# VectorE takes nine of the 64 key multiplies of a paged attention, and five more steps move into the input GEMM

## The chip, the core and the metric

The kernel runs on one core of a Trainium2 chip. The metric is the device time of one execution in microseconds; the median of three runs of the kernel before is 3681.46 us (3681.22 to 3682.97).

## The reference, cut to what matters

One inference step of a two-layer decoder trunk, for a prompt of 1024 tokens and for a sample group of 8 rows of one token each, with the same weights. The change lies in layer 0, in the forgetting attention of the sample group, on its scores against the paged key cache:

```
q, k, v, logf, u = x_sample @ w_in_ab               # 8 heads of 64 for q, k, v; q scaled by 64 ** -0.5
K = cache_fox_k[page_table]                         # per row 16 pages of 128 keys x (8 heads x 64)
sc[b, h, key] = sum_d q[b, h, d] * K[b, key, h, d]  # then + sums of logf, softmax over 2049 keys, times V
```

There are 8 x 16 = 128 pages of keys, each 128 x 512 numbers of 4 bytes (256 KB).

## The kernel before, in words

The kernel writes out the program of each engine by hand; each engine goes through its own list in order, and semaphores tie the lists together. No planner is involved. Prompt and sample tokens share every GEMM: 1032 columns. A weight tile is 128 columns of a weight matrix, 8 blocks of 128 x 128. ScalarE makes its high half (`split_hi`, L311) when TensorE is done with the tile before the last, VectorE its low half (`split_lo`, L315), and TensorE makes 72 products per tile (L330). Tiles alternate between two sets of buffers (`s` = 0 and 1), so a split works one tile ahead of TensorE. ScalarE empties the sums (L666).

The input GEMM of layer 0 has 16 such tiles: four for the queries (`ab_q`), eight for keys and values (`ab_kv`), four for the pooling channels (`ab_u`). Once the sample queries are stored (`q_d`), the key pages can be worked on. A key *step* `u` is two pages (64 steps):

- SP, in `sp_ab_in`, waits until step u-4 is reduced (`pages_used`), then loads both pages into slot u % 4 of `kpage`, each with a page number that it reads from `page_idx` (L1106, L619). Every 8 steps it loads a row of queries for all partitions (`qb`, L617). After the steps in `TILE_AFTER` it also loads a weight tile (L298). At step `NEW_SCORES_AT` + 4 it waits for two small stores and loads `lf_new` and `sc_new`.
- GpSimd, in `pool_keys` (L1122), multiplies the slot by the query row in place (L1127).
- VectorE, in `dve_keys` (L1130), reduces the products over each head's 64 numbers into `sc` (L1133) and frees the slot.

VectorE's list in `dve_ab_in`: a split, then as many steps as `KEYS_IN` says for the slot behind that split, eleven slots, the last behind the first split for the output projection. Two slots begin with copies of suffix sums (L1150, L1151). Ahead of slot 7 stand the gate sums (`dve_gate_sums`, L795 to L799), the split, and the sums over later pages (L1158, L1160). Behind the last slot come `dve_state_sums` and `dve_pool` (L881 to L893), then `dve_keys_beside_naturals`: the other steps, with `dve_new_scores` (L871, L872) ahead of step `NEW_SCORES_AT` = `KEYS_AB` + 8.

Meanwhile TensorE and ScalarE turn keys and values to their natural layout and store them (`pe_naturals`, `act_naturals`, L818, L840, L845). ScalarE then waits for `new_scores`, stores it (L2764), loads two rows `cb` of sums of logf (L972) and only then copies and scales for the causal pooling (`act_pool`, L943, L949, L953, with TensorE's L910 to L937). The prompt's attention begins behind that (`pe_scores`, L1004). Ahead of step 60 GpSimd makes eight masks from `cb` (`pool_mask`, L994).

Of the kernel before, what the change touches and what calls it, by code (L numbers as in the profile page):

```python
# [24 lines left out]
ALU = mybir.AluOpType  # L25
# [6 lines left out]
P = 128  # L32
# [13 lines left out]
FW = FH * FD  # L46
PAGE, NPG = 128, 16
# [14 lines left out]
def hybrid_step(nc, A, O):  # L62

    with ExitStack() as ctx:
        sems = {}

        def sem(name):
            if name not in sems:
                sems[name] = ctx.enter_context(nc.semaphore(name))
            return sems[name]  # L70

        def sb(name, shape, dt=F32, at=None):
            return (at or ctx).enter_context(nc.sbuf_tensor(name, shape, dt))
# [8 lines left out]
        kpage = sb("kpage", [P, 4, 2, FW])  # L82
        qb = sb("qb", [P, 2, FW])
# [184 lines left out]
        def step(name):  # L268
            return next(names.index(name) + 1 for names in STEPS.values() if name in names)
# [24 lines left out]
        def load_tile(sp, s, g, src):  # L294

            sp.wait_ge(hi_ready, 2 * g - 1 + s)
            sp.wait_ge(lo_ready, 2 * g - 1 + s)
            sp.dma_start(raw_w[:, s], src).then_inc(w_loaded[s], 16)  # L298
# [82 lines left out]
        def chain(eng, name):  # L381

            s, n = sem(name + "_chain"), chains.setdefault(name, [0])

            def then(ins):
                n[0] += 1
                ins.then_inc(s, 1)
                eng.wait_ge(s, n[0])
            return then
# [204 lines left out]
        def ab_tile(name, c):  # L594

            if name == "ab_out":
                return kview(A["w_out_ab"][0])[:, :, P * c:P * (c + 1)]
            c0 = AB_COL[name] + P * c
            return win_ab[:, :, c0:c0 + P]

        def sp_ab_in(sp):
            for i in (("ab_q", 1), ("ab_kv", 0), ("ab_kv", 1)):
                for s in range(2):
                    load_tile(sp, s, G0[i[0]] + i[1], ab_tile(i[0], 2 * i[1] + s))
            sp.wait_ge(pe_steps, step("gate_turned"))
            sp.dma_start(w_pl[:], A["w_pool"][0].rearrange("g c e -> c g e")).then_inc(sem("w_pool_in"), 16)
            sp.wait_ge(sem("pages_in"), 32)
            sp.wait_ge(sem("x_back"), 16)
            sp.wait_ge(sem("xs_lo"), DC)
            sp.wait_ge(sem("q_stored"), 16)  # L610
            tiles_left = [(name, i, s) for name, i in (("ab_kv", 2), ("ab_kv", 3), ("ab_u", 0), ("ab_u", 1), ("ab_out", 0)) for s in range(2)]
            for u in range(N_STEP):
                b, slot = u // (NPG // 2), u % 4
                if u >= 4:
                    sp.wait_ge(pages_used, u - 3)
                if u % (NPG // 2) == 0:
                    sp.dma_start(qb[:, b % 2], q_d[b:b + 1, :].to_broadcast([P, FW])).then_inc(sem(f"q_row_loaded{b % 2}"), 16)  # L617
                for e in range(2):
                    sp.dma_start(kpage[:, slot, e], A["cache_fox_k"][0, ds(page(sp, 2 * u + e), 1)].rearrange("a t h d -> (a t) (h d)")  # L619
                                 ).then_inc(page_loaded[slot], 16)  # L620
                if u in TILE_AFTER:
                    name, i, s = tiles_left.pop(0)
                    load_tile(sp, s, G0[name] + i, ab_tile(name, 2 * i + s))
                if u == NEW_SCORES_AT + 4:
                    sp.wait_ge(sem("q_stored"), 32)
                    sp.wait_ge(sem("lf_stored"), 48)
                    sp.dma_start(lf_new[:], O["fox_logf_sample"].rearrange("a b t h -> a (b t h)").to_broadcast([P, DECB * FH])).then_inc(sem("new_in"), 16)
                    sp.dma_start(sc_new[:], ks_d.rearrange("b h -> (b h)").unsqueeze(0)).then_inc(sem("new_in"), 16)
                if u == 7:
                    sp.wait_ge(pe_steps, step("lfT_ready"))  # L630
                    sp.dma_start(kst[0:DECB * PBUF, 0, :],
                                 A["state_pool"][0].rearrange("b t c -> (b t) c")).then_inc(sem("w_pool_in"), 16)
                    sp.dma_start(O["pool_state_sample"][0, :, 0:PBUF - 1, :], A["state_pool"][0, :, 1:PBUF, :]).then_inc(sem("stored"), 16)
# [51 lines left out]
        def dve_ab_in(dve):  # L685
# [3 lines left out]
            for g in range(G0["ab_kv"], G1["ab_u"]):  # L689
                if g == G0["ab_u"]:  # L690
                    dve_gate_sums(dve)
                for s in range(2):
# [10 lines left out]
                    if g > G0["ab_kv"] or s:  # L703
                        for _ in range(KEYS_IN[2 * (g - G0["ab_kv"]) + s - 1]):
                            dve_keys(dve, u)
# [155 lines left out]
        def dve_keys_beside_naturals(dve):  # L861
            for u in range(KEYS_AB, N_STEP):
                if u == NEW_SCORES_AT:
                    dve_new_scores(dve)
                dve_keys(dve, u)

        def dve_new_scores(dve):

            then = chain(dve, "dve")
            dve.wait_ge(act_steps, step("s_nat_ready"))  # L870
            then(dve.tensor_tensor(s_qk[:], q_row[:], s_nat[:, 0], ALU.mult))  # L871
            dve.tensor_reduce(tiny[0:DECB, 8:8 + FH], s_qk[:].rearrange("b (h d) -> b h d", h=FH),  # L872
                              AX.X, ALU.add).then_inc(dve_steps, mark("new_scores"))
# [217 lines left out]
        page_loaded = [sem(f"page_loaded{slot}") for slot in range(4)]  # L1091
        pages_used = sem("pages_used")
        N_STEP = DECB * NPG // 2
        KEYS_IN = (3, 4, 5, 4, 5, 4, 5, 4, 4, 5, 4)
        KEYS_AB = sum(KEYS_IN)
        TILE_AFTER = [3] + [sum(KEYS_IN[:n]) + 4 for n in range(1, 10)]
        NEW_SCORES_AT = KEYS_AB + NT
        VALUES_FROM = 4
        N_GROUP = N_STEP // 2

        def value_groups(p):

            return [m for m in range(N_GROUP) if VALUES_FROM + m * (N_PAIR - 1 - VALUES_FROM) // (N_GROUP - 1) == p]

        def page(sp, j):
            return sp.value_load(page_idx[0:1, j:j + 1], min_val=0, max_val=NPHYS - 1)  # L1106

        def sp_pages(sp):
# [10 lines left out]
            sp.wait_ge(sem("pT_ready"), 2 * N_PAIR)  # L1119
            sp.dma_start(x[:, 0:4], x_d[:, 0:4]).then_inc(sem("x_back"), 16)  # L1120

        def pool_keys(pool, u):  # L1122

            b, slot = u // (NPG // 2), u % 4
            pool.wait_ge(page_loaded[slot], 32 * (u // 4 + 1))
            pool.wait_ge(sem(f"q_row_loaded{b % 2}"), 16 * (b // 2 + 1))
            pool.tensor_tensor(kpage[:, slot], kpage[:, slot], qb[:, b % 2].unsqueeze(1).to_broadcast([P, 2, FW]),  # L1127
                               ALU.mult).then_inc(sem("keys_multiplied"), 1)

        def dve_keys(dve, u):  # L1130
            b, g, slot = u // (NPG // 2), 2 * (u % (NPG // 2)), u % 4
            dve.wait_ge(sem("keys_multiplied"), u + 1)
            dve.tensor_reduce(sc[:, b, :, g:g + 2].rearrange("p h g -> p g h"),  # L1133
                              kpage[:, slot].rearrange("p g (h d) -> p g h d", h=FH), AX.X,
                              ALU.add).then_inc(pages_used, 1)
# [174 lines left out]
        def pool_attention(pool):  # L1310
            for u in range(N_STEP):
                if u == N_STEP - 4:
                    for n in range(8):
                        pool_mask(pool, n)
                pool_keys(pool, u)
            for p in range(N_PAIR):
                for n in range(2 * p + 8, min(2 * p + 10, N_ATT)):
                    pool_mask(pool, n)
                if p == 0:
                    pool_own(pool)  # L1320
                    pool_sample_max(pool)
                if p == 2:
                    pool_sample_sum(pool)
# [1355 lines left out]
        def _(sp):  # L2679
            sp_setup(sp)  # L2680
            sp_ab_in(sp)
            wo = square(A["w_out_ab"][0])
            sp_pages(sp)
# [176 lines left out]
```

## Time and profile before

| | |
|---|---|
| median of three runs | 3681.46 us |
| profiled execution | 3681.19 us |
| its span | 3679.4 us |
| TensorE products busy | 3342.7 us, 91% |
| VectorE busy | 1434.3 us, 39% |
| ScalarE busy | 1023.9 us, 28% |
| GpSimd busy | 341.4 us, 9% |
| key multiplies on GpSimd (L1127) | 64, 157.4 us |
| key reductions on VectorE (L1133) | 64, 77.3 us |

Busy times are sums over the whole span; what the change touches lies between 116 us (first key multiply) and 314.3 us (last key reduction). Shares of a span say little about such a stretch, so the rows below are of the stretch itself.

### The profile page before, as it was taken

What the parts mean: (1) busy time and instruction counts of PE and PEld (TensorE: products, weight loads), DVE (VectorE), ACT (ScalarE), POOL (GpSimd) and SP (SyncE); (2) the same over time, 40 slices, a digit from 0 to 9 for tenths busy, and PEclk for the clock granted to TensorE, in tenths of its full rate; (3) what the DMA queues carried; (4) which work ended last, traced back from release to release, by engine and by line L of the source; (5) the groups of instructions that cost most, each with busy time, mean ns of one, the idle gap of its engine ahead of it and who ended that gap; (6) DMA issues with size and microseconds to landing.
All of it is one profiled execution on the core that took longest, in us unless ns stands there. A gap on an engine that the chain in (4) does not pass through costs nothing.

```text
span 3679.4 us, 54475 instructions
## 1 busy us (share of the span) xinstructions
PE 3342.7 (91%) x21318; PEld 3152.9 (86%) x21318; DVE 1434.3 (39%) x2140; ACT 1023.9 (28%) x1411; POOL 341.4 (9%) x255
## 2 busy tenths in 40 slices
PE   7986889799899999999899955797999899999997
PEld 5974458798899999999889944796989899999996
DVE  1465553615442212213504456856154422122126
ACT  2123452514231111112423335435132411111112
POOL 1674111000100000001000020010001000000001
PEclk8997999999999999999999987899999999999998
DMA  4674751425111111111221114422261111111112
GB/s 134 193 238 159 240 168 40 120 67 208 46 36 49 47 46 46 46 46 40 61 77 55 57 54 155 132 69 86 74 235 40 35 49 47 46 46 46 46 39 59
DMA packets 366887, 319.90 MB, mean 87 GB/s; under 512 B 19696, under 2 KB 308897, under 8 KB 366227
## 3 DMA queue, kind: packets, MB, share of 16 engines
q1 hardware_dynamic: 346671, 295.66, 25.7%
q10 hardware_dynamic: 19940, 21.96, 1.8%
q8 instruction: 82, 1.34, 0.1%
q0 software_dynamic: 144, 0.52, 0.0%
q14 instruction: 50, 0.41, 0.0%
HBM read 287.69 MB, written 30.74 MB: 87 GB/s over the span
## 4 chain that ended last, share of the span: by engine, by line
PE 78%; DVE 8%; issue 4%; ACT 3%; DMA 3%; POOL 2%; SPq 1%; ACTq 0%; DVEq 0%; POOLq 0%
PE ps L330 65%; POOL kpage L1127 2%; PE ps L1731 2%; PE ps L345 1%; PE ps L1467 1%; DVE spl_w L315 1%; PE ps L1709 1%; PE ps L722 1%; PE ps L1057 1%; SPq L1106 1%; PE ps L1077 1%; ACT x L1526 1%; DVE x L1512 1%; DMA vpage<-in_cache_fox_v 1%; PE ps L1004 1%
## 5 line engine op out<-in xcount | busy, mean ns | idle before, releaser
L330 PE MATMUL ps<-xs,spl_w 128*128 128x344 f32 x12456 | 1986.8, 322 | 31.9 <-DVE spl_w L315 13.4
L330 PEld LDWEIGHTS ps<-xs,spl_w 128*128 128x128 f32 x12456 | 1980.9, 189 | 34.5 <-issue 19.2
L315 DVE TENSOR_TENSOR spl_w<-raw_w,spl_w 128x1024 fp32r<-128x1024 f32 x268 | 337.5, 1259 | 750.0 <-ACT spl_w L311 746.0
L330 PE MATMUL ps<-hs,spl_w 128*128 128x344 f32 x3168 | 500.6, 320 | 0.0
L330 PEld LDWEIGHTS ps<-hs,spl_w 128*128 128x128 f32 x3168 | 499.8, 188 | 0.0
L311 ACT CAST spl_w<-raw_w 128x1024 fp32r<-128x1024 f32 x268 | 279.4, 1043 | 352.3 <-PE ps L330 333.5
L1947 DVE TENSOR_TENSOR sum_x<-sq,ps 128x1032 f32<-128x1032 f32 x44 | 54.1, 1230 | 351.5 <-PE ps L330 351.5
L1931 ACT CAST hs<-sum_x 128x1032 f32 (+1 forms) x44 | 46.4, 1055 | 472.1 <-DVE sum_x L1947 472.1
L1451 POOL MEMSET sum_x<- 128x1032 f32 x6 | 5.8, 960 | 1737.0 <-DVE hs L1949 1438.1
L1127 POOL TENSOR_TENSOR kpage<-kpage,qb 128x1024 f32<-128x1024 f32 x64 | 157.4, 2486 | 77.5 <-DMA kpage<-in_cache_fox_k 77.5
L1417 DVE SCALAR_TENSOR_TENSOR x<-x,ps 128x1032 f32 (+1 forms) x48 | 59.0, 1228 | 263.8 <-PE ps L330 263.8
L1435 ACT ACTIVATE sq<-x 128x1032 f32 (+1 forms) x48 | 51.3, 1068 | 394.8 <-DVE x L1417 224.1
L1927 ACT ACTIVATE sq<-ps 128x1032 f32<-128x1032 f32 x44 | 45.5, 1033 | 339.4 <-PE ps L330 334.7
L1458 POOL TENSOR_TENSOR sum_x<-sum_x,x 128x1032 f32<-128x1032 f32 x42 | 101.9, 2427 | 345.7 <-DVE x L1417 151.3
L330 PE MATMUL ps<-mem_s,spl_w 128*128 128x256 f32 x768 | 102.2, 290 | 28.7 <-DVE spl_w L315 16.4
L330 PEld LDWEIGHTS ps<-mem_s,spl_w 128*128 128x128 f32 x768 | 96.4, 194 | 35.6 <-DVE spl_w L315 19.4
L1426 DVE TENSOR_TENSOR sum_sq<-sum_sq,sq 128x1032 f32<-128x1032 f32 x42 | 94.3, 2244 | 62.7 <-ACT sq L1435 62.7
L345 PE MATMUL ps<-xs,spl_w 128*128 128x344 f32 x432 | 77.0, 343 | 36.9 <-DVE xs L1530 36.9
L1419 DVE TENSOR_TENSOR x<-x,ps 128x1032 f32 (+1 forms) x32 | 39.3, 1230 | 179.0 <-PE ps L330 179.0
L345 PEld LDWEIGHTS ps<-xs,spl_w 128*128 128x128 f32 x432 | 75.3, 207 | 39.5 <-issue 38.0
L1133 DVE TENSOR_REDUCE sc<-kpage 128x16 f32<-128x1024 f32 x64 | 77.3, 1217 | 65.3 <-POOL kpage L1127 65.2
L1949 DVE TENSOR_TENSOR hs<-sum_x,hs 128x1032 f32 (+1 forms) x44 | 54.3, 1234 | 66.2 <-ACT hs L1931 66.2
(393 smaller groups left out, 2872.1 us busy)
## 6 DMA issues: line engine op xcount, KB each, us to landing
kpage<-in_cache_fox_k SPq DMA_DIRECT2D x128, 256.0 KB, 3.4
vpage<-in_cache_fox_v SPq DMA_DIRECT2D x128, 256.0 KB, 2.9
raw_w<-in_w_gate SPq DMA_DIRECT2D x44, 512.0 KB, 3.7
raw_w<-in_w_up SPq DMA_DIRECT2D x44, 512.0 KB, 3.7
mkv<-in_cache_mem_k SPq DMA_DIRECT2D x16, 1024.0 KB, 8.4
raw_w<-in_w_down SPq DMA_DIRECT2D x32, 512.0 KB, 3.7
raw_w<-in_w_in_cd SPq DMA_DIRECT2D x28, 512.0 KB, 3.6
spill_d<-acc ACTq DMA_DIRECT2D x16, 516.0 KB, 2.7
```

The costliest lines, as they stand in the source:

```text
L311: act.copy(spl_w[:, s, 0], raw_w[:, s]).then_inc(hi_ready, 1)
L315: dve.tensor_tensor(spl_w[:, s, 1], raw_w[:, s], spl_w[:, s, 0].bitcast(F32), ALU.subtract).then_inc(lo_ready, 1)
L330: mm = pe.matmul(ps[:, 3 * s + t, 0:width], spl_w[:, s, a, k], part[:, k, width * t:width * (t + 1)], start=(k == 0 and step == 0), stop=( ...
L345: mm = pe.matmul(ps_set[s][:, t], spl_w[:, s, a, k], act_in[:, b, k, TB * t:TB * (t + 1)], start=(k == 0 and step == 0), stop=(k == DC - 1 ...
L1127: pool.tensor_tensor(kpage[:, slot], kpage[:, slot], qb[:, b % 2].unsqueeze(1).to_broadcast([P, 2, FW]), ALU.mult).then_inc(sem("keys_mult ...
L1133: dve.tensor_reduce(sc[:, b, :, g:g + 2].rearrange("p h g -> p g h"), kpage[:, slot].rearrange("p g (h d) -> p g h d", h=FH), AX.X, ALU.ad ...
L1417: ins = dve.scalar_tensor_tensor(out=xm, in0=xm, scalar=ALPHA, in1=ps_set[s], op0=ALU.mult, op1=ALU.add)
L1426: dve.tensor_tensor(sum_sq[:], sum_sq[:], sq[:], ALU.add).then_inc(sem("sq_used"), 1)
L1458: pool.tensor_tensor(sum_x[:], sum_x[:], chunk(x, 2 * i + s), ALU.add).then_inc(sem("sum_x_ready"), 1)
L1731: mm = pe.matmul(xo_ps[:, 2 * h + dc], mem_n[:, a, MD * h + P * dc:MD * h + P * (dc + 1)], pTx[:, i % 2, 2 * h + a], start=(a == 0), stop= ...
L1947: dve.tensor_tensor(blocks(sum_x[:]), blocks(sq[:]), ps_set[1], ALU.mult).then_inc(set_free[1], 1)
L1949: dve.tensor_tensor(hs[:, 1, ds(i, 1)].rearrange("p a n -> p (a n)"), sum_x[:], hs[:, 0, ds(i, 1)].bitcast(F32).rearrange("p a n -> p (a n)"),
```

## The change

`KEYS_IN` becomes 3, 5, 5, 5, 5, 5, 5, 4, 5, 5, 5: 52 of the 64 steps stand in VectorE's list of the input GEMM, where 47 stood. `NEW_SCORES_AT` follows from it: 60, before 55. `TILE_AFTER` follows too. The last step of each slot of five (steps 7, 12, 17, 22, 27, 32, 41, 46 and 51) is multiplied by VectorE itself, right ahead of its own reduction of that step; GpSimd leaves it out, and VectorE's waits for GpSimd count GpSimd's steps alone. The loads that stood at step `NEW_SCORES_AT` + 4 = 59 now stand at the last step, 63.

```diff
-                if u == NEW_SCORES_AT + 4:
+                if u == min(NEW_SCORES_AT + 4, N_STEP - 1):
...
-        KEYS_IN = (3, 4, 5, 4, 5, 4, 5, 4, 4, 5, 4)
+        KEYS_IN = (3, 5, 5, 5, 5, 5, 5, 4, 5, 5, 5)
...
+        ON_VECTOR = [sum(KEYS_IN[:n + 1]) - 1 for n in range(len(KEYS_IN)) if KEYS_IN[n] == 5]
...
+        def multiply_keys(engine, u):
+            b, slot = u // (NPG // 2), u % 4
+            engine.wait_ge(page_loaded[slot], 32 * (u // 4 + 1))
+            engine.wait_ge(sem(f"q_row_loaded{b % 2}"), 16 * (b // 2 + 1))
+            return engine.tensor_tensor(kpage[:, slot], kpage[:, slot], qb[:, b % 2].unsqueeze(1).to_broadcast([P, 2, FW]), ALU.mult)
...
         def pool_keys(pool, u):
...
+            if u not in ON_VECTOR:
+                multiply_keys(pool, u).then_inc(sem("keys_multiplied"), 1)
 
         def dve_keys(dve, u):
             b, g, slot = u // (NPG // 2), 2 * (u % (NPG // 2)), u % 4
-            dve.wait_ge(sem("keys_multiplied"), u + 1)
+            if u in ON_VECTOR:
+                chain(dve, "dve")(multiply_keys(dve, u))
+            dve.wait_ge(sem("keys_multiplied"), sum(v not in ON_VECTOR for v in range(u + 1)))
```

## Rows read from the trace of the kernel before

**Rows 1.** The page: busy us of each engine, share of the span, instructions.
```profile
PE 3342.7 (91%) x21318; PEld 3152.9 (86%) x21318; DVE 1434.3 (39%) x2140; ACT 1023.9 (28%) x1411; POOL 341.4 (9%) x255
```
**Rows 2.** The chain of waits, 90 to 420 us, shares by line.
```profile
by line: POOL kpage L1127 19.2%; issue 17.0%; PE ps L330 10.8%; SPq L1106 4.3%; PE ps L925 3.3%; PE ps L1057 3.2%; DMA kpage<-in_cache_fox_k 3.1%; PE ps L1004 2.8%; DVE gates L798 2.7%; PE ps L1077 2.7%; PE ps L1220 2.3%; DVE sc L1133 2.1%;
```
**Rows 3.** Waits, 116 to 320 us: total us, times, longest.
```profile
POOL kpage L1127 <- DMA kpage<-in_cache_fox_k: 77.5, 21, 41.9
...
ACT u_nat L943 <- issue: 8.7, 1, 8.7
...
PE ps L330 <- DVE spl_w L315: 6.5, 2, 6.0
```
**Rows 4.** Timeline of TensorE: start, us; idle before and what ended it.
```profile
127.93 22.96 PE L330 MATMUL ps<-xs,spl_w 128*128 128x344 f32 x144
...
176.72 23.08 PE L330 MATMUL ps<-xs,spl_w 128*128 128x344 f32 x144
...
217.58 24.35 PE L330 MATMUL ps<-xs,spl_w 128*128 128x344 f32 x144 [5.97 <-DVE spl_w L315]
242.46 11.63 PE L330 MATMUL ps<-xs,spl_w 128*128 128x344 f32 x72 [0.54 <-DVE spl_w L315]
```
**Rows 5.** Timelines of VectorE and GpSimd; L315 in 128 to 254 us (ns).
```profile
192.96 3.22 DVE L315 TENSOR_TENSOR spl_w<-raw_w,spl_w 128x1024 fp32r<-128x1024 f32 x1
...
207.06 9.03 DVE L798 TENSOR_TENSOR gates<-gates 128x8 f32<-128x8 f32 x6
...
217.44 3.85 DVE L1158 TENSOR_TENSOR lf_pg<-lf_pg 128x64 f32<-128x64 f32 x15
...
206.33 9.34 POOL L1127 TENSOR_TENSOR kpage<-kpage,qb 128x1024 f32<-128x1024 f32 x4 [0.81 <-DMA kpage<-in_cache_fox_k]
...
302.13 1.69 POOL L994 TENSOR_TENSOR cbd_too<-cb,future 128x128 f32<-128x128 f32 x4
...
L315 DVE TENSOR_TENSOR spl_w<-raw_w,spl_w x10: 1217/2276/3222, 129.8 to 253.4; 128x1024 fp32r<-128x1024 f32 x10
```
**Rows 6.** Timelines of ScalarE and VectorE ahead of pooling, and TensorE's first scores.
```profile
283.08 0.32 ACTq L859 DMA_DIRECT2D out_pool_state_sample<-s_nat  x1
287.44 1.68 DVE L871 TENSOR_TENSOR s_qk<-q_row,s_nat 8x512 f32<-8x512 f32 x1
291.05 1.93 ACT L943 COPY u_nat<-ps 128x1024 f32<-128x1024 f32 x2 [8.71 <-issue]
313.10 1.22 DVE L1133 TENSOR_REDUCE sc<-kpage 128x16 f32<-128x1024 f32 x1 [1.09 <-POOL kpage L1127]
316.96 0.80 PE L1004 MATMUL ps<-proj 64*128 64x128 f32 x4 [1.04 <-ACT proj L953]
```
**Rows 7.** Timeline of SP's DMA issues.
```profile
140.92 8.02 SPq L619 DMA_DIRECT2D kpage<-in_cache_fox_k  x8
...
227.15 7.99 SPq L619 DMA_DIRECT2D kpage<-in_cache_fox_k  x8
235.25 0.39 SPq L298 DMA_DIRECT2D raw_w<-in_w_out_ab  x1
236.41 1.42 SPq L619 DMA_DIRECT2D kpage<-in_cache_fox_k  x2
```
**Rows 8.** 139 to 206 us: L1127, L1133 (ns min/median/max), page landing, SP's waits.
```profile
L1127 POOL TENSOR_TENSOR kpage<-kpage,qb x23: 2367/2397/3403, 141.0 to 203.1; 128x1024 f32<-128x1024 f32 x23
L1133 DVE TENSOR_REDUCE sc<-kpage x23: 1205/1221/1224, 144.4 to 205.5; 128x16 f32<-128x1024 f32 x23
...
kpage<-in_cache_fox_k SPq DMA_DIRECT2D x49, 256.0 KB, 3.3
...
SPq L1106 <- DVE sc L1133: 4.2, 5, 2.0
SPq L617 <- DVE sc L1133: 2.1, 1, 2.1
```
**Rows 9.** Windows: length, busy us (x) of PE, PEld, DVE, ACT, POOL; clock, DMA, GB/s.
```profile
254.00:290.00 36.00, 21.41 (x118) 16.06 (x116) 21.56 (x25) 12.54 (x20) 30.99 (x14) 0.72 0.97 322
```

More of the change, by code:

```diff
@@ L1120, in sp_pages @@
             sp.dma_start(x[:, 0:4], x_d[:, 0:4]).then_inc(sem("x_back"), 16)
-        def pool_keys(pool, u):
[L1124 to L1128, printed above, removed]
+        def multiply_keys(engine, u):
[3 more added lines that the diff above has]
+            return engine.tensor_tensor(kpage[:, slot], kpage[:, slot], qb[:, b % 2].unsqueeze(1).to_broadcast([P, 2, FW]), ALU.mult)
+        def pool_keys(pool, u):
+            if u not in ON_VECTOR:
+                multiply_keys(pool, u).then_inc(sem("keys_multiplied"), 1)
         def dve_keys(dve, u):
             b, g, slot = u // (NPG // 2), 2 * (u % (NPG // 2)), u % 4
-            dve.wait_ge(sem("keys_multiplied"), u + 1)
+            if u in ON_VECTOR:
+                chain(dve, "dve")(multiply_keys(dve, u))
+            dve.wait_ge(sem("keys_multiplied"), sum(v not in ON_VECTOR for v in range(u + 1)))
             dve.tensor_reduce(sc[:, b, :, g:g + 2].rearrange("p h g -> p g h"),
```

## The prediction

> **What bounds the kernel now.** I read the page first: TensorE is busy nearly throughout, VectorE and GpSimd little [rows 1]. That is an average; the change touches only 116 to 315 us. So next came the chain of waits over 90 to 420 us: its largest piece is GpSimd's key multiply L1127, with more than TensorE's products L330 [rows 2]. The waits of 116 to 320 us then name who stands still: GpSimd 77.5 us for key pages (41.9 of it before the first), TensorE 6.5 us in two places for split weights, and ScalarE 8.7 us before the copy L943 [rows 3].
>
> Two stages have different ends. In the input GEMM a tile takes TensorE 11.54 us (23.08 for 144 matmuls, two tiles); six tiles with the small products between them took 71.9 us (127.93 to 199.80), 11.98 a slot [rows 4]. VectorE must deliver each tile's low half before the tile ahead of it is done, but stands in an order written out: split, then the slot's key steps. It is late once by 5.97 us, behind the gate sums, and once by 0.54 [rows 4, 5]. Beside the natural-layout turns TensorE is half idle, and the end is set by `new_scores`: ScalarE waits for it before it loads `cb` and starts the pooling copies. ScalarE issued its last store before that at 283.1 us, VectorE reached L871 at 287.44, behind twelve key steps after the last split, and u_nat follows at 291.05; from there TensorE and ScalarE go one after the other to the first scores L1004 at 316.96 [rows 6]. The last reduction ended at 314.3 (313.10 + 1.22), ahead of that, and VectorE's first work on scores needs L1004 [rows 6]. So the nine steps behind `new_scores` end nowhere on the path.
>
> **What supplies a key step.** Four rows, all near one another:
> - SP: page loads follow each other at 1.09 us (eight in 7.99), 2.18 a step; a weight tile or a query row between them pushes the next load by 0.5 (the eight end at 235.14, so the last began at 234.8; tile at 235.25; next load at 236.41, 1.6 and not 1.1 behind) [rows 7].
> - GpSimd: median 2.40 us [rows 8].
> - The ring of four pages: load u waits for reduction u-4; then 0.7 to the first issue, 1.1 to the second, 3.3 to landing, 2.4 multiply, 1.2 reduce = 8.7 us for four steps, 2.18 a step [rows 7, 8].
> - VectorE operations with two operands in SBUF stand behind GpSimd's running multiply: the split is 1.22 us at its shortest, 2.28 in the median, 3.22 at its longest, the six tiny gate sums took 9.03 us beside GpSimd and the fifteen sums L1158 after it had stopped 3.85; the reduction stays at 1.22 [rows 5, 8].
>
> In 139 to 206 us SP waited only 6.3 us (4.2 and 2.1), and GpSimd worked 23 steps of 2.4 (55 of 67) [rows 8]. SP, GpSimd and the ring are all nearly full; taking a fifth of GpSimd's work away leaves the other two.
>
> **The change part by part.**
> *Order.* Slots go from 3,4,5,4,5,4,5,4,4,5,4 to 3,5,5,5,5,5,5,4,5,5,5. Ahead of the gate sums stand 33 steps and not 30, from there to the split of the last GEMM tile 9 and not 8, then 5 as before, behind the last split and ahead of `new_scores` 13 (5 + 8) and not 12 (4 + 8), and behind it 4 and not 9. So at three points in a row VectorE's list grows, by 3, 1 and 1 step, and the five steps leave the one part that ends nowhere: their leaving gains nothing.
>
> *Multiplies on VectorE.* Nine leave GpSimd (9 x 2.4 = 21.6 us of it) and cost VectorE between 1.2 us (GpSimd idle, shortest split) and 3.4 (behind a multiply, longest split) [rows 5, 8]. I take 1.2, since SP's pace leaves GpSimd idle just where the fifth page is multiplied. Below nothing: a vector step saves 1.2 of the multiply's latency when nothing else holds it.
>
> *Walk up to the gate sums.* With the four rows above I went through the steps from u=8 (first load 140.92, as before [rows 7]; up to there nothing changes but step 7, whose page is in by 141.0, when GpSimd begins it now, and is then reduced before the next split). A load starts 2.18 after the last (0.5 more past a tile or query row), not before reduction u-4 + 0.7; it lands 4.4 later; GpSimd takes 2.4; a split waits for the running multiply. The reduction that closes a slot, and the end of the split behind it, come out at: u=12 158.9, split 161.3; u=17 172.1, split 175.2; u=22 186.0, split 188.4; u=27 199.2, split 202.3 (196.2 in the trace of before: 192.96 + 3.22); u=32 213.1 (in the trace the gate sums' first wait begins at 207.06, so +6.3 with the copies ahead of it). A slot of five thus takes 13.8 us, 2.75 a step, against TensorE's 11.98. The slack of VectorE is used up: TensorE ends tiles at 188.3 and 199.8 [rows 4], so the third split is just in time and it waits 2.5 us for the fourth (before: none). Checked on the kernel before, the same rules put the split that began at 192.96 at 196.3.
>
> *Gate sums.* As before four pages (33 to 36) stand for GpSimd while they run, and each of the first four sums waits for one of its multiplies: GpSimd runs to about 221.5 (before 215.67), the split ends at 223.6 and not 217.5 (TensorE starts at 217.58 [rows 4]): +6.1. This includes the 2.5 just named. Bounds: 3 us less if VectorE gets the first sums in ahead of GpSimd's page 33, 2.4 more if one more page collides.
>
> *Slot 8.* Five steps and not four between the splits for the last two tiles; with one query row more in SP's list, the later split ends at 251.0 (before 242.4, as TensorE's start at 242.46 shows), TensorE needs it at 241.9 + 6.1 = 248.0, so it waits 3.0 and not 0.54: +2.5. The GEMM ends 8.6 later, the split behind it as well (264.2; the last split of before starts at 253.4 and takes 2.3, 255.7).
>
> *Up to `new_scores`.* One step more, multiplied and reduced by VectorE: 1.2 + 1.2 = +2.4; at the pace of this stage (12 steps in 31.8 us, 2.65 a step, from 255.6 to 287.4) the price is nearly the same. DMA is at 97% there and its traffic to this point is not smaller [rows 9]. `new_scores` at 287.4 + 8.6 + 2.4 = 298.4, +11.0. ScalarE's stores would be done at 283.1 + 8.6 = 291.7, so it waits for this.
>
> *After it.* The 25.9 us of ScalarE and TensorE up to 316.96 (291.05 to 316.96) hold nothing of the change. GpSimd makes the masks before step 60 still, now with four steps and not nine behind `new_scores`; masks 3.3 (four take 1.69, there are eight [rows 5]), four steps 9.6, one reduction 1.2 and up to 10 us for `cb` to land make 24 against 29.5 us (287.44 to 316.96): covered, but were the cover gone each us would count. The load of lf_new moves to step 63, behind the last page, with 20 us to spare. Later stages only move.
>
> *Sum:* 6.1 + 2.5 + 2.4 = 11.0. The profiled execution took 3681.19 us (span 3679.4 and 1.8 around it), the median of the runs is 3681.46, 0.3 more. 3681.2 + 11 = 3692.
>
> The trace shows a page load's issue at 1.09 us beside 3.3 to landing [rows 7, 8]. The Trainium skill (DMA: Bandwidth & Descriptors, Issuing engines are not separate DMA queues) calls the time for initiating a DMA "usually small relative to the DMA itself"; by that SP would set no pace here and the first rival below would hold, by the row it does not.
> The spread of the split (1.22 to 3.22) shows two-operand work queueing behind GpSimd [rows 5]. The Trainium skill (SBUF — State Buffer, Who interferes with whom) states that a VectorE instruction with two SBUF inputs and a GpSimd instruction that reads SBUF exclude each other for the whole instruction; the new multiply is one, and by this rule it cannot be 1.2 wherever GpSimd is at work; where three meet it that way, the sum is that of rival C.
>
> **The rivals.**
> *A: the slots hold.* The vector multiply makes five steps fit into 11.98 us (2.39 a step; SP alone would need 5 x 2.18 + 0.8 = 11.7). Then the gate part is unchanged and only slot 8 (0 to 2.5) and the step more (2.4) remain: 3681.2 + 2.4 to 4.9 = 3684 to 3686. For it: SP's bare 11.7. Against: the ring's 2.18 leaves nothing for the split and the suffix copies that stand ahead of a reduction.
> *B: faster.* GpSimd, relieved of 21.6 us, is idle at the gate sums and the splits; from a slot pace under 11.98 us on, VectorE comes early. Then 6.5 us of TensorE's waits go, and 13 steps at 2.3 with 2.9 of small work take 32.8 and not 34.0 (253.4 to 287.4), -1.2: 3681.2 - 7.7 = 3673.5. Against: four pages always stand ready at the gate sums, since the ring refills while VectorE is away [rows 5].
> *C: the multiplies collide.* If three of the vector multiplies ahead of the gate sums wait out a GpSimd step, 3 x 2.4 = 7 more: 3699.
>
> **How the numbers follow.** Forecast 0.49 (own range 3687 to 3697), A 0.27, B 0.14, C 0.10. About 0.2%, 7.4 us, is what a measurement of this kernel can tell from no change: slower means over 3688.8, faster under 3674.1. Slower: C and the forecast without the 0.04 of it below that line, 0.55. Faster: B without 0.02 that fall short, 0.12. Same: the rest, 0.33. The range 3677 to 3699 leaves out B and half of C, 0.17 or so.
>
> **What would show it.** Slots of five near 13.8 us between splits; SP waiting little; TensorE waiting for L315 about 15 us (before 6.5); vector multiplies mostly 1.2 us; L871 near 298 us and L943 three and a half us behind it; the last reduction well ahead of L1004 near 328. It is wrong if slots of five take 12 us or less, if the gate sums take under 5 us, or if L1004 comes no later than 320.

## The result, and the profile after

Median 3695.41 us over eight runs (3690.97 to 3701.48), the kernel before 3683.1 (3681.22 to 3686.18) over eight: ratio 1.0033, interval 1.0024 to 1.0043, or 12.3 us of 3683. The change makes the kernel slower, by about what was forecast (11).

The profiled execution (span 3689.2 us) entered the loop of the GEMM (the first 144 matmuls of L330) at 101.46 us, that of before at 104.32, for reasons that lie ahead of everything changed. So 2.86 is added to a time of after wherever it is set beside one of before, and "from the loop's start" is used for the experiments.

Timeline of TensorE, after; the answers to [rows 4]:
```profile
125.07 22.96 PE L330 MATMUL ps<-xs,spl_w 128*128 128x344 f32 x144
...
173.86 23.08 PE L330 MATMUL ps<-xs,spl_w 128*128 128x344 f32 x144
...
199.13 13.16 PE L330 MATMUL ps<-xs,spl_w 128*128 128x344 f32 x72 [1.80 <-DVE spl_w L315]
221.11 25.48 PE L330 MATMUL ps<-xs,spl_w 128*128 128x344 f32 x144 [8.82 <-DVE spl_w L315]
249.35 13.16 PE L330 MATMUL ps<-xs,spl_w 128*128 128x344 f32 x72 [2.76 <-DVE spl_w L315]
```
Three waits for a split where there were two, 13.4 us in all for 6.5, and slow tiles behind them: 13.16 us behind the first and the third, where an undisturbed tile takes 11.6, and 25.48 for the two tiles behind the second (24.35 before, 23.08 undisturbed).

Timeline of VectorE, after, from the last step ahead of the gate sums to the new scores (the answers to [rows 5, 6]); then L1127 and L315 as in [rows 8] and [rows 5], from 136 to 210 and from 128 to 262 us:
```profile
207.18 1.22 DVE L1127 TENSOR_TENSOR kpage<-kpage,qb 128x1024 f32<-128x1024 f32 x1
208.43 1.22 DVE L1138 TENSOR_REDUCE sc<-kpage 128x16 f32<-128x1024 f32 x1
209.56 0.21 DVE L795 COPY gates<-ps 128x64 f32<-128x64 f32 x1
...
209.94 9.69 DVE L798 TENSOR_TENSOR gates<-gates 128x8 f32<-128x8 f32 x6
...
219.84 1.22 DVE L315 TENSOR_TENSOR spl_w<-raw_w,spl_w 128x1024 fp32r<-128x1024 f32 x1
...
246.10 3.19 DVE L315 TENSOR_TENSOR spl_w<-raw_w,spl_w 128x1024 fp32r<-128x1024 f32 x1
...
259.78 3.14 DVE L315 TENSOR_TENSOR spl_w<-raw_w,spl_w 128x1024 fp32r<-128x1024 f32 x1
...
298.50 0.67 DVE L871 TENSOR_TENSOR s_qk<-q_row,s_nat 8x512 f32<-8x512 f32 x1
...
L1127 POOL TENSOR_TENSOR kpage<-kpage,qb x21: 2371/2402/3391, 142.5 to 209.9; 128x1024 f32<-128x1024 f32 x21
L1127 DVE TENSOR_TENSOR kpage<-kpage,qb x6: 1214/1216/1226, 137.0 to 207.2; 128x1024 f32<-128x1024 f32 x6
...
L315 DVE TENSOR_TENSOR spl_w<-raw_w,spl_w x10: 1216/1408/3193, 126.9 to 259.8; 128x1024 fp32r<-128x1024 f32 x10
```
The gate sums (from their copies L795 on) are reached at 212.4 on the clock of before (209.56 + 2.86) and not at 206.7, and take 9.69 for 9.03. All six vector multiplies of this stretch last 1.22.

ScalarE and TensorE behind the new scores:
```profile
289.29 0.32 ACTq L859 DMA_DIRECT2D out_pool_state_sample<-s_nat  x1
...
301.10 1.93 ACT L943 COPY u_nat<-ps 128x1024 f32<-128x1024 f32 x2 [12.54 <-issue]
...
326.80 0.49 PE L1004 MATMUL ps<-proj 64*128 64x128 f32 x4 [1.04 <-ACT proj L953]
```
ScalarE now stands 12.5 us for the new scores, 8.7 before [rows 3]. L1004 begins 12.7 us later (326.80 + 2.86 against 316.96), and the output projection 13.0 later; what follows takes as long as before. The last key reduction ends at 321.5, 5 us ahead of L1004, and VectorE then waits 4.5 us for it.

### The profile page after: what moved, and what is told of

Its sections match the earlier page's. It is cut to its first block, busy times and chain, and to the rows that moved or that the text cites. A ratio compares the mean times of both kernels' runs of the same rounds, so it can differ in the third digit from the quotient of the medians.

```text
span 3689.2 us, 54484 instructions
## 1 busy us (share of the span) xinstructions
PE 3337.7 (90%) x21318; PEld 3150.2 (85%) x21318; DVE 1441.3 (39%) x2149; ACT 1024.0 (28%) x1411; POOL 320.9 (9%) x246
## 4 chain that ended last, share of the span: by engine, by line
PE 77%; DVE 8%; issue 5%; DMA 3%; ACT 3%; POOL 2%; SPq 1%; DVEq 0%; ACTq 0%; POOLq 0%
PE ps L330 65%; PE ps L1736 2%; POOL kpage L1127 2%; PE ps L1472 1%; DVE spl_w L315 1%; PE ps L1714 1%; PE ps L722 1%; PE ps L1057 1%; DVE x L1517 1%; PE ps L1077 1%; PE ps L345 1%; DMA vpage<-in_cache_fox_v 1%; PE ps L1004 1%; SPq L1107 1%; PE ps L1225 1%
## 5 line engine op out<-in xcount | busy, mean ns | idle before, releaser
L330 PE MATMUL ps<-xs,spl_w 128*128 128x344 f32 x12456 | 1990.2, 322 | 38.8 <-DVE spl_w L315 20.3
L330 PEld LDWEIGHTS ps<-xs,spl_w 128*128 128x128 f32 x12456 | 1984.3, 190 | 41.6 <-DVE spl_w L315 22.1
L315 DVE TENSOR_TENSOR spl_w<-raw_w,spl_w 128x1024 fp32r<-128x1024 f32 x268 | 335.3, 1251 | 742.4 <-ACT spl_w L311 738.4
L330 PE MATMUL ps<-hs,spl_w 128*128 128x344 f32 x3168 | 500.6, 320 | 0.0
L330 PEld LDWEIGHTS ps<-hs,spl_w 128*128 128x128 f32 x3168 | 499.8, 188 | 0.0
L1127 POOL TENSOR_TENSOR kpage<-kpage,qb 128x1024 f32<-128x1024 f32 x55 | 136.9, 2518 | 97.7 <-DMA kpage<-in_cache_fox_k 97.7
L330 PE MATMUL ps<-mem_s,spl_w 128*128 128x256 f32 x768 | 102.2, 290 | 28.7 <-DVE spl_w L315 16.5
L330 PEld LDWEIGHTS ps<-mem_s,spl_w 128*128 128x128 f32 x768 | 96.3, 194 | 35.6 <-DVE spl_w L315 19.5
```

The source lines that it names most:

```text
L315: dve.tensor_tensor(spl_w[:, s, 1], raw_w[:, s], spl_w[:, s, 0].bitcast(F32), ALU.subtract).then_inc(lo_ready, 1)
L330: mm = pe.matmul(ps[:, 3 * s + t, 0:width], spl_w[:, s, a, k], part[:, k, width * t:width * (t + 1)], start=(k == 0 and step == 0), stop=( ...
L1127: return engine.tensor_tensor(kpage[:, slot], kpage[:, slot], qb[:, b % 2].unsqueeze(1).to_broadcast([P, 2, FW]), ALU.mult)
```

## The experiments

All were timed in five rounds beside the kernel before, except half pages (one) and the last (three). The slot in the table is the mean of four: from the split ahead of slot 3 to the copies L795 ahead of the gate sums, 20 steps (18 in the old order). Some kernels are alike up to the gate sums, and so show how far a slot strays between executions: 13.5, 13.8 and 13.6 (changed, k3, k8), 12.6, 12.8 and 12.6 (before, k5, k9), 13.7 and 13.5 (k10, k11). A difference of 0.3 us in a slot says nothing. Waits for splits are TensorE's, in the profiled execution. "Projection" is the start of the output projection from the loop's start, less the 429.1 us of the kernel before; it is of one execution, and strays from the timed ratio by some us, most in all-on-GpSimd and fixed pages (5 and 6).

| kernel | ratio to before, interval | slot, us | waits for splits, us | projection |
|---|---|---|---|---|
| before | | 12.6 | 6.5 | 0 |
| changed | 1.0033 (1.0024 to 1.0043) | 13.5 | 13.4 | +13.0 |
| k1 all on GpSimd | 1.0031 (1.002 to 1.0043) | 14.2 | 16.8 | +16.9 |
| k2 old order, nine on VectorE | 1.0006 (0.9996 to 1.0015) | 12.7 | 8.5 | -0.4 |
| k3 new scores at 55 | 1.0009 (1.0 to 1.0018) | 13.8 | 16.6 | +3.7 |
| k4 fixed pages | 1.0009 (1.0001 to 1.0018) | 13.4 | 16.8 | +9.7 |
| k5 old order, new scores at 53 | 0.9996 (0.9987 to 1.0005) | 12.8 | 6.3 | +0.7 |
| k7 half pages | 1.0003 (0.9993 to 1.0012) | 13.0 | 9.2 | +3.1 |
| k8 gate steps on VectorE | 1.0015 (1.0007 to 1.0024) | 13.6 | 7.2 | +6.3 |
| k9 old order, gate steps, 53 | 0.9991 (0.9983 to 1.0) | 12.6 | 3.0 | -1.4 |
| k10 two of five on VectorE | 1.0045 (1.0031 to 1.0059) | 13.7 | 15.9 | +16.1 |
| k11 = k10 + gate steps, 55 | 0.9992 (0.9982 to 1.0002) | 13.5 | 8.3 | -3.6 |
| k12 old order, two a slot, gate steps, 53 | 0.9988 (0.9978 to 0.9999) | 12.8 | 4.4 | -4.9 |
| k13 = k10 + half pages | 0.9995 (0.9985 to 1.0004) | 12.6 | 5.6 | -0.7 |

**k1: the order without the vector multiplies.** Edit to the changed kernel:
```diff
-        ON_VECTOR = [sum(KEYS_IN[:n + 1]) - 1 for n in range(len(KEYS_IN)) if KEYS_IN[n] == 5]
+        ON_VECTOR = []
```


> The changed kernel's order (52 steps in the GEMM's list, new scores at step 60) with all 64 multiplies left on GpSimd. My theory (the order costs, the vector multiply pays a little back): a slot of five is five multiplies of 2.4 us plus the wait of one split, about 15 us against the 13.9 us of the changed kernel, so the gate sums start some 4 us later still and the time is 3698 to 3704 us. Rival (the multiply on VectorE is what costs, by colliding with GpSimd): without it the time falls, to the kernel before or at most 3690.

Measured 3697.87 us beside 3685.48 of the kernel before. The ratio cannot be told from the changed kernel's: without the vector multiplies the time did not fall, so the rival falls and the order is what costs. What the multiplies pay back is small. The copies ahead of the gate sums, in k1, k3 and k8 (the last two are the changed kernel up to there):
```profile
215.79 0.22 DVE L795 COPY gates<-ps 128x64 f32<-128x64 f32 x1
...
214.21 0.21 DVE L795 COPY gates<-ps 128x64 f32<-128x64 f32 x1
...
209.99 0.22 DVE L795 COPY gates<-ps 128x64 f32<-128x64 f32 x1
```
From the loop's start that is 112.5 us in k1 (215.79 - 103.29), 111.0 in k3 and 107.9 in k8; in the changed kernel it is 108.1, before 102.4. So k1 comes latest, by 1.5 to 4.6 us. The slot was 14.2 us, less than the 15 expected.

**k2: the vector multiplies without the order.**
```diff
-        KEYS_IN = (3, 5, 5, 5, 5, 5, 5, 4, 5, 5, 5)
+        KEYS_IN = (3, 4, 5, 4, 5, 4, 5, 4, 4, 5, 4)
...
+        ON_VECTOR = [sum(KEYS_IN[:n + 1]) - 1 for n in (1, 2, 3, 4, 5, 6, 8, 9, 10)]
```


> The order of the kernel before (47 steps, new scores at 55), with the last step of nine slots multiplied by VectorE. My theory: the supply gets a little quicker, TensorE's waits of 6.5 us shrink by 1 to 4 us and new scores come 2 to 5 us earlier: 3677 to 3681 us. Rival (the vector multiplies are the cost): slower than before by 5 us or more, 3688 or above.

3687.87 beside 3685.48, no difference clear of noise. Neither theory: the wait at the gate sums shrank from 5.97 to 5.11, the one in slot 8 grew from 0.54 to 3.43. The slot stayed at 12.7. The multiplies neither cost nor bring anything that can be measured.

**k3: the new scores ahead of step 55.**
```diff
-        NEW_SCORES_AT = KEYS_AB + NT
+        NEW_SCORES_AT = 55
```


> The changed kernel with the new scores back ahead of step 55. My theory: the chain to attention goes over the new scores; ScalarE's last store is issued 9 us before VectorE reaches them, so about 8 us come back, first scores that much earlier, 3686 to 3689 us. Rival (only the stretched GEMM counts, and what ends behind it is the supply of keys): no difference, 3695.

3688.24 beside 3685.48: 1.0009, against 1.0033 of the changed kernel, so about 9 us come back, as expected, although TensorE waited more for splits in the profiled run (16.6 us). TensorE's first scores begin 212.6 us from the loop's start (before 212.6, changed 225.3). That is more than the wait alone: the pooling itself is faster. Windows over pooling, first of the changed kernel, then of this one (length, busy us of PE, PEld, DVE, ACT, POOL, then TensorE's clock, DMA share, GB/s):
```profile
301.00:327.00 26.00, 23.79 (x171) 23.73 (x172) 6.22 (x6) 9.37 (x13) 12.62 (x12) 0.79 0.47 142
```
```profile
294.00:316.00 22.00, 20.96 (x189) 20.90 (x188) 8.60 (x8) 9.46 (x13) 20.34 (x16) 0.99 0.73 218
```
From L943 to L1004 the changed kernel takes 25.7 us at a clock of 0.79 in the mean, after TensorE had stood for ScalarE (8.3 us ahead of L922); this one 21.5 at 0.99, with no stand of TensorE ahead of L922. Of the 12.7 us by which the first scores come earlier, 8.6 are the copy L943 and 4.2 the pooling behind it. The kernel before pools as slowly as the changed one: 25.9 us, and from 291 to 317 us the clock is 0.79, after a stand of 4.4 us. So the slow pooling is not a cost of the change; it is what k3 wins beyond the wait. At the output projection 3.7 us of delay are left.

**k4 and k7: what supplies the pages.** k4 leaves out the look-up of the page numbers and takes the key pages in fixed order; k7 also leaves out half of each row from step 4 on. Both attend to the wrong keys; multiplies and reductions are as many and as long as before.
```diff
-  sp.dma_start(kpage[:, slot, e], A["cache_fox_k"][0, ds(page(sp, 2 * u + e), 1)]...
+  sp.dma_start(kpage[:, slot, e], A["cache_fox_k"][0, 2 * u + e:2 * u + e + 1]...                     # k4
...
+  W = FW if u < 4 else FW // 2
+  sp.dma_start(kpage[:, slot, e, 0:W], A["cache_fox_k"][0, 2 * u + e:2 * u + e + 1, :, 0:W // FD]...  # k7
```


> The changed kernel, but the key pages are taken in the order 0, 1, 2, ... with addresses known in advance, so the look-up in the page table is left out for the keys (the values still use it). SP then reads no register for a page load. My theory (SP's 1.09 us for a load holds the supply, directly and in the ring's latency): loads are issued 0.4 us apart, slots of five fall from 13.9 to about 12.2 us, TensorE's waits shrink to the gate part, 3680 to 3686 us. Rival (the latency of landing, the DMA engines or VectorE's own list hold the slot): slots stay above 13.3 us and the time within 3 us of 3695.

The slot stayed at 13.4 us and TensorE waited 16.8: my theory of SP fell. SP waited for reductions instead; its waits from 139 to 206 us, first of the changed kernel, then of k4:
```profile
SPq L1107 <- DVE sc L1138: 6.1, 5, 2.0
SPq L617 <- DVE sc L1138: 1.2, 1, 1.2
```
```profile
SPq L619 <- DVE sc L1138: 33.4, 18, 6.9
SPq L617 <- DVE sc L1138: 6.7, 3, 3.8
```
The landing got longer (median 4.2 us for 3.4 between 150 and 206 us). The time fell to 1.0009, more than the slot explains and more than its own trace bears out (+9.7 us); that is left open.

> The changed kernel with key pages taken in fixed order (no page table look-up for the keys) and, from step 4 on, only the first half of each page's row loaded: half the bytes of the keys. The order of the lists, the multiplies and the reductions stay. My theory now (the slot of five is held by the ring of four pages: landing under load, multiply, reduction): landing falls from 4.2 us to under 3, slots of five fall from 13.5 to below 12.3 us, and TensorE's waits outside the gate part go. Rival (the lists of GpSimd and VectorE themselves hold it): slots stay above 13 us.

Landing 2.9 us as expected, but the slot 13.0: the theory wanted it below 12.3. Half the bytes brought 0.4 us a slot against k4, little more than a slot strays.

**k10 and k13: two of five on VectorE, alone and with half pages.**
```diff
-        ON_VECTOR = [sum(KEYS_IN[:n + 1]) - 1 for n in range(len(KEYS_IN)) if KEYS_IN[n] == 5]
+        starts = [sum(KEYS_IN[:n]) for n in range(len(KEYS_IN))]
+        ON_VECTOR = sorted({a + d for a, k in zip(starts, KEYS_IN) if k == 5 for d in (1, k - 1)})
```


> The changed kernel, but VectorE multiplies two of the five steps of a slot (the second and the last) and not one. My theory now (GpSimd's multiplies and VectorE's two-operand work do not overlap, so a slot costs at least their sum: before 4.5 x 2.4 + 1.2 = 12.0, with all on GpSimd 5 x 2.4 + 1.2 = 13.2, changed 4 x 2.4 + 2 x 1.2 = 12.0, here 3 x 2.4 + 3 x 1.2 = 10.8, each plus about 1.5 us in which GpSimd waits for a page): slots fall from 13.5 to 12.2 to 12.8 us, TensorE's wait before the gate sums goes, the time is 0.998 to 0.9995 of the changed kernel. Rival (the pages' supply holds the slot): slots stay above 13.2 us and the time where it was.

The slot is 13.7 us and the time 1.0045: the theory that the shared work of GpSimd and VectorE sets the slot by itself fell too; GpSimd waits longer for pages.

> Both at once: two of the five steps of a slot multiplied by VectorE, and key pages taken in fixed order with half the bytes from step 4 on. Alone, the first left the slot at 13.7 us (changed kernel 13.5), the second brought it to 13.0. Theory of two limits (the shared work of GpSimd and VectorE at 12.0 or more a slot, and the ring's supply of pages, each hiding behind the other): together the slot falls to 11.0 to 12.2 us, more than the sum of the two, and TensorE waits for no split before the gate sums. Rival (the fifth step costs VectorE's own list its time: reductions, multiplies, splits in a row): the slot stays at 12.8 to 13.2 us.

12.6 us: better than half pages alone by 0.4 and than two multiplies alone by 1.1, short of the theory's 12.2 and better than the rival's 12.8. No split was late before the gate sums, as the theory had it. Windows from 156 to 210 us and GpSimd's wait for pages, of the changed kernel, of k10 and of k13:
```profile
156.00:210.00 54.00, 52.20 (x320) 51.85 (x319) 38.16 (x39) 7.99 (x8) 40.12 (x17) 0.97 0.81 248
POOL kpage L1127 <- DMA kpage<-in_cache_fox_k: 16.5, 5, 4.0
```
```profile
156.00:210.00 54.00, 51.76 (x318) 51.42 (x317) 43.87 (x40) 7.97 (x8) 32.27 (x12) 0.97 0.77 235
POOL kpage L1128 <- DMA kpage<-in_cache_fox_k: 21.9, 7, 6.2
```
```profile
156.00:210.00 54.00, 53.82 (x340) 53.34 (x338) 53.62 (x45) 8.00 (x9) 37.76 (x14) 1.00 0.54 155
POOL kpage L1129 <- DMA kpage<-in_cache_fox_k: 16.2, 5, 5.8
```
With less work GpSimd only waited longer (16.5, then 21.9 us of 54). With the pages cheaper as well, VectorE is busy 53.6 of 54 us. Not all of that is work; its two-operand instructions in k13, 156 to 204.6 us (busy us, mean ns):
```profile
L1129 DVE TENSOR_TENSOR kpage<-kpage,qb 128x1024 f32<-128x1024 f32 x8 | 16.1, 2010 | 0.0
L315 DVE TENSOR_TENSOR spl_w<-raw_w,spl_w 128x1024 fp32r<-128x1024 f32 x4 | 9.0, 2256 | 0.0
```
Both take 1.22 where GpSimd stands still, so some 10 of these 48.6 us are VectorE standing behind GpSimd (my estimate: 8 x 0.8 + 4 x 1.0). The third limit is VectorE's list together with these collisions, at 12.6 us a slot. Even then five steps do not go into TensorE's 11.98.

**k8: nothing for GpSimd to do beside the gate sums.** Changed kernel with steps 33 to 36 on VectorE too:
```diff
+        ON_VECTOR = [...] + [33, 34, 35, 36]
```


> The changed kernel with the four steps behind the gate sums, 33 to 36, multiplied by VectorE as well, after the sums, so GpSimd has nothing to do while they run. My theory (each of the first four gate sums waits out one of GpSimd's multiplies): the six sums take under 2.5 us and not 9.7, TensorE's wait there falls from 8.8 to 1 to 3 us, four multiplies of 1.25 us come back in the slot behind; the GEMM ends 4 to 6 us earlier, the time is 0.9985 to 0.999 of the changed kernel, about 1.002 of the kernel before. Rival (the sums are slow by themselves, by their chain of waits): they stay above 8 us and nothing is gained.

1.0015, 0.9982 of the changed kernel by the two ratios. The sums and the split behind them, and TensorE there:
```profile
210.37 1.17 DVE L798 TENSOR_TENSOR gates<-gates 128x8 f32<-128x8 f32 x6
...
211.75 1.22 DVE L315 TENSOR_TENSOR spl_w<-raw_w,spl_w 128x1024 fp32r<-128x1024 f32 x1
...
213.02 13.15 PE L330 MATMUL ps<-xs,spl_w 128*128 128x344 f32 x72 [1.90 <-DVE spl_w L315]
229.69 13.12 PE L330 MATMUL ps<-xs,spl_w 128*128 128x344 f32 x72 [3.52 <-DVE spl_w L315]
```
Six sums in 1.17 us and not 9.69: they were waiting for GpSimd's multiplies, shown. The wait of 8.82 became 1.90, and 3.52 came back a tile later. The time is somewhat lower than the 0.9985 expected.

**k5, k9, k11, k12: towards a better version.** k5 is the kernel before with `NEW_SCORES_AT = 53`; k9 is that with steps 30 to 33 on VectorE; k11 is k10 with steps 33 to 36 on VectorE and new scores at 55; k12 is the old order with
```diff
+        ON_VECTOR = sorted({a + d for a, k in zip(starts, KEYS_IN) if k > 3 for d in (1, k - 1)} | {30, 31, 32, 33})
+        NEW_SCORES_AT = 53
```


> The kernel before with its new scores two steps earlier, at 53. My theory (two chains meet at the attention: new scores to pooling to TensorE's first scores, and the supply of the other keys to VectorE): TensorE's first scores come 5 to 9 us earlier, but VectorE ends its last key reduction 3.6 us before the point at which it begins the attention in the kernel before, so at most 2 to 3 us come back: 0.9993 of the kernel before. Rival (the new scores alone are the path): 8 us come back, 0.9978.

As my theory had it. TensorE's first scores came 9.3 us earlier (203.3 us from the loop's start, before 212.6), VectorE's first work on them 0.3 (213.25 for 213.58): the other keys hold it. This is the second chain, whose nine steps behind `new_scores` the prediction said end nowhere on the path: before, that holds by 2.2 us (VectorE's wait for L1004), in the changed kernel by 4.5.

> The order of the kernel before with new scores at step 53 and only steps 30 to 33, those beside the gate sums, multiplied by VectorE. My theory: gate sums under 2.5 us, no wait of TensorE there, both chains to the attention 5 to 7 us earlier: 0.998 to 0.9985 of the kernel before, faster than both. Rival (VectorE's list gets longer by what the sums get shorter): no difference from the kernel before, 0.9995 to 1.0005.

0.9991, short of the 0.998 to 0.9985 expected. One wait of TensorE is left (2.99 us), VectorE began the attention 7.4 us earlier, but the projection began only 1.4 earlier. Why 6 us are lost again inside the attention is not settled.

> The same two multiplies of each slot of five on VectorE, also steps 33 to 36 beside the gate sums, and the new scores ahead of step 55. My theory: the three costs of the change (slots, gate sums, new scores) are all taken back; output projection 5 to 9 us earlier than in the kernel before, 0.9975 to 0.999 of it. Rival (attention gives back what comes early, as with new scores at 53 in the old order): 0.999 to 1.0005.

0.9992, outside the theory's range and inside the rival's; the interval takes in both.

> The order of the kernel before (47 steps in the GEMM's list), new scores ahead of step 53, the second and last step of each slot on VectorE and steps 30 to 33 beside the gate sums. My theory: no wait of TensorE for a split in the GEMM above 1 us; the keys behind it still take their 2.65 us each, 17 of them, so this ends the stage: 0.998 to 0.9992 of the kernel before, somewhat behind the version with five to a slot. Rival: as fast or faster than that version, since slots of five bring nothing.

0.9988 (interval to 0.9999), 3673.64 us beside 3679.36: within the theory's range, but it and k11 cannot be told apart, so the rival is not out. The one wait left is 4.39 us, not under 1. It beats the kernel before by about 4 us, barely clear of noise, and it is the lowest of many versions tried, which flatters it. Its slots are as long as before (12.8), and k9, without their multiplies, has 0.9991: that two multiplies a slot bring anything is not shown.

## Why the prediction was right

Times on the clock of the kernel before:

| step | forecast | measured |
|---|---|---|
| splits behind the reductions of u=12, 17, 22, 27 end | 161.3, 175.2, 188.4, 202.3 | 160.9, 172.7, 186.8, 201.9 |
| mean slot | 13.8 stated, 13.6 by its own walk (158.9 to 213.1 in four) | 13.5 |
| vector multiply | 1.2 | 1.21 to 1.23, each of nine |
| TensorE's waits | 2.5, then gates, 3.0 | 1.80, 8.82, 2.76 |
| split behind the gate sums | +6.1 | +6.4 |
| end of the GEMM | +8.6 | +11.3 |
| L871 | +11.0 | +13.9 |
| ScalarE's wait ends, L943 | +11.0 | +12.9 |
| first scores L1004 | +11.0 | +12.7 |

**Order.** That VectorE's list grows at three points, and that what leaves the end of the stage was free, is the prediction's core, and k3 and k1 show it: 9 us hang on the position of the new scores alone, and the order costs with or without vector multiplies. k2 shows the other half: the multiplies without the order cost nothing that can be measured.

**Gate sums.** Four waits for GpSimd, 9.7 us, as worked out; k8 takes them away. Of the 6.4 us by which the split behind them is later, 5.7 stood ahead of L798 already (209.94 + 2.86 against 207.06) and 0.7 is the sums' own. The Trainium skill (SBUF — State Buffer, Who interferes with whom) has them exclude each other: the trace agrees, 1.17 us against 9.69. The new multiply is of the same kind but met GpSimd idle each time, so rival C's price was not paid. Where VectorE takes two of five it is paid in part: 1.59 us in the mean in k10's slots, 2.01 in k13's, up to 3.33.

**Slot 8 and the GEMM's end.** The wait was 2.76 for 3.0. The GEMM ends 11.3 later and not 8.6, for two reasons: the split for the last tile ends at 252.2 and not at 251.0, and the last tile takes 13.16 us and not 11.63. The second, 1.5 us, is a term that the forecast left out: TensorE's clock after a wait. Windows behind the second wait and over the last tile of the changed kernel:
```profile
221.00:229.00 8.00, 7.89 (x34) 7.89 (x35) 7.45 (x20) 0.00 (x0) 0.00 (x0) 0.65 0.00 1
```
```profile
249.35:262.50 13.15, 13.15 (x73) 12.96 (x73) 9.72 (x7) 0.00 (x0) 9.94 (x5) 0.87 0.80 253
```
The granted clock is 0.65 and 0.87 in the mean, so part of each stretch ran at 1.2 and not at 2.4 GHz. The 1.1 us that the two tiles behind the second wait took longer than before (25.48 for 24.35) went into the wait for the next split, which VectorE ended. Before, 0.54 us of waiting had cost the last tile nothing.

This slow clock is not what delayed the kernel. L871 stands in VectorE's list, and these splits waited for neither TensorE nor ScalarE; the last two of the kernel before, to be set beside 246.10 and 259.78:
```profile
240.13 2.28 DVE L315 TENSOR_TENSOR spl_w<-raw_w,spl_w 128x1024 fp32r<-128x1024 f32 x1
...
253.41 2.25 DVE L315 TENSOR_TENSOR spl_w<-raw_w,spl_w 128x1024 fp32r<-128x1024 f32 x1
```
They begin 8.8 and 9.2 us later (with the 2.86), behind the 6.4 of the gate sums. ScalarE had issued its last store (289.29) 9 us before VectorE reached L871 (298.50). So the path is 6.4 + 2.8 + 4.7 = 13.9 in VectorE's list, where 6.1 + 2.5 + 2.4 = 11.0 had been forecast.

**Up to the new scores.** This is the term that was sized too small. Forecast as one step, 2.4; from the last split to L871 it took 38.7 us for 34.0, 4.7. Of that 0.9 is the split itself (3.14 for 2.25), and 3.8 are one step more and a slower pace, 2.74 us a step for 2.65: GpSimd stood 8.9 us for pages there and 5.0 before, with gaps ahead of reductions of 2.3 to 2.9 us several times. Why the pages came later was not tested. 1.0 of it came back, since L871 ran in 0.67 and not 1.68, GpSimd being idle behind step 59; the forecast had not counted on that, and it is luck that it brought the sum closer, to 12.9 at L943 and 12.7 at L1004.

**What the prediction had wrong without harm.** It let SP's 1.09 us per load set the pace of its walk. Taking the look-up away brought 0.1 us a slot (k4), no more than a slot strays: the four pages' way from reduction to landing, the share of VectorE in GpSimd's time, and VectorE's own list stand within about a microsecond of one another, and each hides behind the next. The pace was right since it was worked out with the ring and the lists together.

The Trainium skill (DMA: Bandwidth & Descriptors, Issuing engines are not separate DMA queues) calls the time to initiate a DMA usually small beside the DMA itself, which I had set aside for SP's row. The trace bears that out in part: 1.09 us from load to load beside 3.4 to landing is not small, yet k4 shows that it does not hold the slot by itself. Rival A, which would have followed from it, did not come: the slots are 13.5 and not 11.98.

Rival A failed at its condition, slots of 11.98 (13.5). Rival B failed where it was said to: four pages stood ready at the gate sums.

## What to carry to other kernels

Moving work from a late stage to an early one pays only if the late stage's end was waiting for that work; here it waited for one small step whose place moved along with the count. Before adding a step to a slot, add up every resource that the step takes (page supply, the shared engine time, the list it stands in) against the pace of the engine that must not wait: relieving one of three near-equal limits brought 0 to 0.5 us of a slot of 13.5 here, two at once 0.9. And tie a step that others wait for to what it needs, not to an index that follows another constant.

## What was not expected of the hardware

- A wait of TensorE is often paid again afterwards: in the changed kernel waits of 1.80 and 2.76 us were each followed by a tile of 13.16 us for 11.6 (granted clock 0.87 over the tile), and pooling behind a stand of 8.3 us took 25.7 us at a mean clock of 0.79, for 21.5 at 0.99 in k3. Not always: in k3 waits of 2.18 and 1.71 us were followed by tiles of 11.63 at a clock of 1.00. What decides it was not tested.
- Without the look-up (k4) the page loads landed later, 4.2 us for 3.4 in the median, so that SP's spared time was lost again; at half the bytes (k7) it was 2.9. That loads issued closer behind each other slow one another down fits this, but was not tested by itself.
- The loop of the GEMM starts between 101.5 and 105.4 us from the span's start in the profiled executions, in kernels that are alike up to there; this alone can spread single times by 4 us.
